# A hyena filter computed ahead of the first modulation rows instead of inside the input projection

### What is the reference?

```python
def _hyena_filter(L, p):
    ...
    hdn = jnp.sin(freq * (feats @ p['hy_w1'].astype(F32) + p['hy_b1'].astype(F32)))
    hdn = jnp.sin(freq * (hdn @ p['hy_w2'].astype(F32) + p['hy_b2'].astype(F32)))
    filt = (hdn @ p['hy_w3'].astype(F32)).reshape(L, 2, HY_WIDTH)
    ...
    return filt * decay[:, None, :]

def _long_conv(u, filt, bias):
    ...
    taps = jnp.concatenate([filt[:, 0], jnp.zeros((1, HY_WIDTH), F32), filt[:0:-1, 1]], axis=0)
    kf = jnp.fft.rfft(taps, n=2 * L, axis=0)
    uf = jnp.fft.rfft(u, n=2 * L, axis=1)
    y = jnp.fft.irfft(uf * kf[None], n=2 * L, axis=1)[:, :L]
    return y + u * bias

def _layer(x, xc, c_act, cctx_act, p, rope, last):
    mod = (c_act @ p['w_mod'] + p['b_mod'])[:, None, :]
    sh1, sc1, g1, sh2, sc2, g2 = jnp.split(mod, N_MOD, axis=-1)
    ...
    h = _modulate(_rmsnorm(x, p['norm1_g']), sh1, sc1)
    ...
    proj = h @ p['w_in']
    ...
```

### What does the change do?

All steps of the filter of layer 0 leave the projection and go to the head. PE makes the first argument before the sums of squares, the second after them, then the four tap products and the five spectra into PSUM banks of their own, and waits for DVE to have copied the spectra out before it begins the modulation rows. The filter's weights and tables and the forward table `c_fwd` are loaded before the modulation weights. The scratch tiles of the two layers' filters are apart.

```diff
@@ sync
             sp.dma_start(x_nat[:, 2:4, :], ctx_in[0].rearrange("(t p) d -> p t d", p=P)).then_inc(x_full, 16)
+            load_small(0)
+            sp.dma_start(c_fwd[:], k_fwd).then_inc(fwd_full, 16)
             load_wdt(0)
             for m in range(6):
                 load_first_mod(m)
...
             for s in range(RING):
                 load_in(0, s)
-                if s == 1:
-                    load_small(0)
-            for dst, src in ((t_mask, k_sq[:, 4:6, :]), (c_fwd, k_fwd), (c_inv, k_inv), (c_rope, k_rope)):
+            for dst, src in ((t_mask, k_sq[:, 4:6, :]), (c_inv, k_inv), (c_rope, k_rope)):
@@ tensor
                 if l == 0:
+                    t_h = t_args[0][2]
+                    pe.wait_ge(hyw_full, 16 * 9)
+                    p.sig(mm(ps[0:64, 6, 0:L], t_w1[0:33, :], t_feats[0:33, :], start=True, stop=True), "filt_psum")
                     for k in range(KD):
                         stat(k, T)
+                    p.after("sine_ready")
+                    p.sig(mm(ps[0:64, 7, 0:L], t_w2[0:64, :], t_h[0:64, 0, :], start=True, stop=True), "filt_psum")
                     pe.wait_ge(small_full, 16 * SMALL_LOADS)
...
                     p.sig(last, "vec_transposed")
+                    p.after("sine_ready")
+                    for t in range(2):
+                        for j in range(2):
+                            last = mm(ps[:, 2 * t + j, :], t_h[0:64, 1, t * P:(t + 1) * P], t_w3[0:64, j * 512:(j + 1) * 512],
+                                      start=True, stop=True)
+                    p.sig(last, "filt_psum")
+                    p.after("taps_ready")
+                    pe.wait_ge(fwd_full, 16)
+                    for b, col, src in ((0, 0, t_sum), (1, P, t_sum), (2, 4 * P, t_diff), (3, 3 * P, t_diff), (7, 5 * P, t_sum)):
+                        for t in range(2):
+                            last = mm(ps[:, b, :], c_fwd[:, t, col:col + P], src[:, t, :], start=(t == 0), stop=(t == 1))
+                    p.sig(last, "spectra_psum")
                     p.after("cact_ready")
+                    p.after("spec_ready")
 
                     for m in range(MODS_FIRST):
                         first_mod_rows(m)
@@ tensor, at_piece (the same kind of lines leave in_piece)
-                    if l == 0 and s == S_SINE0:
-                        pe.wait_ge(hyw_full, 16 * 9)
-                        p.sig(mm(ps[0:64, ACC, 0:L], t_w1[0:33, :], t_feats[0:33, :], start=True, stop=True), "filt_psum")
-                    if l == 0 and s == S_SINE1:
-                        p.after("sine_ready")
-                        p.sig(mm(ps[0:64, ACC, L:2 * L], t_w2[0:64, :], t_h[0:64, 0, :], start=True, stop=True), "filt_psum")
-                    if l == 0 and s in (S_TAPS, S_TAPS + 1):
-                        filter_taps(2 * (s - S_TAPS))
-                    if l == 0 and s in (S_SPEC, S_SPEC + 1, S_SPEC + 2):
-                        filter_spectrum(2 * (s - S_SPEC))
-                    if l == 0 and s == S_SPEC + 3:
-                        p.after("spec_ready")
@@ scalar
                     act.preload_act_table(ACT.Silu)
+                    sine(0, 0)
                     p.after("vec_transposed")
...
                     p.sig(A(cact[:, :, 1], vecT[:, 0, V_CC:V_CC + 8], ACT.Silu), "cact_ready")
+                    sine(0, 1)
@@ vector
                 if l == 0:
+                    argument(0, 0, ps[0:64, 6, 0:L])
+                    argument(0, 1, ps[0:64, 7, 0:L])
                     p.after("cact_ready")
...
+                    p.after("filt_psum")
+                    for t in range(2):
+                        for j in range(2):
+                            p.link(TT(t_filt[:, t, j * 512:(j + 1) * 512], ps[:, 2 * t + j, :], t_decay[:, t, :], ALU.mult))
+                    p.settle()
+                    p.chain(V.memset(t_filt[0:1, 0, 512:1024], 0.0))
+                    p.link(TT(t_sum[:], t_filt[:, :, 0:512], t_filt[:, :, 512:1024], ALU.add))
+                    p.link(TT(t_diff[:], t_filt[:, :, 0:512], t_filt[:, :, 512:1024], ALU.subtract))
+                    p.settle()
+                    p.sig(TT(t_sum[0:1, 0, :], t_sum[0:1, 0, :], t_hyb[0:1, :], ALU.add), "taps_ready")
+                    p.own("taps_ready")
+                    p.after("spectra_psum")
+                    V.tensor_copy(spec[:, 0:4, :], ps[:, 0:4, :])
+                    p.sig(V.tensor_copy(spec[:, 4, :], ps[:, 7, :]), "spec_ready")
                     p.after("first_mods")
                     read_mod(0, 0, 16)
```

More of the change, by code:

```diff
@@ L81 @@
 S_SQUARES, S_ROOTS, S_ROPE = 21, 23, 24
-S_SINE0, S_SINE1, S_TAPS, S_SUMS, S_SPEC = 1, 4, 6, 8, 9
 V_SINE0, V_SINE1, V_TAPS = 6, 9, 12
@@ L248, in backbone @@
         qkT = at("qkT", 132, [4, 5, P])
-        t_filt, t_sum, t_diff = at("t_filt", 104, [2, D]), at("t_sum", 112, [2, 512]), at("t_diff", 116, [2, 512])
+        t_filt, t_sum, t_diff = at("t_filt", 88, [2, D]), at("t_sum", 96, [2, 512]), at("t_diff", 100, [2, 512])
         t_mod = at("t_mod", 104, [4, 512])
@@ L256, in backbone @@
         t_w3, t_decay = at("t_w3", 156, [D]), at("t_decay", 160, [2, 512])
-        t_arg, t_k, t_h = at("t_arg", 172, [L]), at("t_k", 173, [L]), at("t_h", 174, [2, L])
+        t_args = [(at(f"t_arg{i}", kb, [L]), at(f"t_k{i}", kb + 1, [L]), at(f"t_h{i}", kb + 2, [2, L])) for i, kb in enumerate((164, 172))]
         t_w1, t_w2, t_feats = at("t_w1", 168, [HD]), at("t_w2", 168.25, [HD]), at("t_feats", 168.5, [L])
@@ L287, in backbone @@
         m_used = sem("m_used")
-        sq_full, consts_full, x_full = sem("sq_full"), sem("consts_full"), sem("x_full")
+        sq_full, consts_full, x_full, fwd_full = sem("sq_full"), sem("consts_full"), sem("x_full"), sem("fwd_full")
         small_full, hyw_full = sem("small_full"), sem("hyw_full")
@@ L687, in _ @@
                     p.after("spec_ready", 5)
+                t_h = t_args[1][2]
                 def cum_rows(h):
@@ L789, in in_piece @@
                 def in_piece(s):
[L792 to L795, removed]
                     if state_at(s) is not None:
@@ L1104, in modulate_h, with sine @@
                     p.sig(ins, "h_hi_ready")
-            def sine(i):
+            def sine(l, i):
+                t_arg, _, t_h = t_args[l]
                 p.after("arg_ready")
@@ L1169, in _ @@
                         if 2 <= k < 7:
-                            act.wait_ge(S["spectra_psum"], 5 + k - 1)
+                            act.wait_ge(S["spectra_psum"], 1 + k - 1)
                             p.sig(A(spec[:, k - 2, :], ps[:, (0, 1, 2, 3, 7)[k - 2], :], ACT.Copy), "spec_ready")
@@ L1209, in _ @@
                         p.sig(A(xbc[:, 2 * idx:2 * idx + 2, 0:wide], xbc[:, 2 * idx:2 * idx + 2, 0:wide], ACT.Silu), "conv_ready")
[L1210 to L1213, removed]
                     if s == S_DT:
@@ L1386, in _ @@
                             if l == 0 and v in (V_SINE0, V_SINE1):
-                                sine(int(v == V_SINE1))
+                                sine(1, int(v == V_SINE1))
                             if r == 0 and f > 0:
@@ L1490, in argument @@
             def argument(l, i, src):
+                t_arg, t_k, _ = t_args[l]
                 p.after("filt_psum")
@@ L1598, in _ @@
                         p.sig(TS(dtr[:], dt[:], 1e-37, None, ALU.max), "dt_floor")
[L1599 to L1602, removed]
+                    if l == 0 and s == 3:
+                        dve.wait_ge(consts_full, 48)
                         p.link(V.tensor_copy(maskb[:], t_mask[:]))
@@ L1605, in _ @@
                         p.settle()
[L1606 to L1624, removed]
                     if s == S_CUMS:
```

### What did one profiled run look like?

The page is one execution under the profiler, slowest core; times in us unless marked ns, Lnnn a source line. Parts: engine busy times, 40 slices in busy tenths (PEclk is TensorE's granted clock), DMA queues, the critical chain, the costliest instruction groups (busy, mean ns, idle before and its releaser), DMA issues. The chain is left out here.

```text
span 1504.2 us, 19677 instructions
## 1 busy us (share of the span) xinstructions
PE 1362.3 (91%) x8356; PEld 1087.5 (72%) x8356; DVE 696.3 (46%) x1108; ACT 541.1 (36%) x890; POOL 1.7 (0%) x8
## 2 busy tenths in 40 slices
PE   5799999988978789999999999989995877899997
PEld 2476787766646567777777778748895656899996
DVE  0544244665445645342222223355477546555554
ACT  4442423552033333222212222245455233544442
POOL 0000000000000000000000000000000000000000
PEclk9799999999989999999999999999998999999998
DMA  9442333432101114545555542213342102365652
GB/s 296 154 138 83 112 94 104 141 112 70 42 1 29 29 56 144 160 140 168 168 168 165 161 145 90 85 41 99 89 122 84 58 27 60 124 183 183 183 180 84
DMA packets 171615, 172.02 MB, mean 114 GB/s; under 512 B 9572, under 2 KB 169990, under 8 KB 171528
## 3 DMA queue, kind: packets, MB, share of 16 engines
q1 hardware_dynamic: 169684, 170.41, 36.7%
q10 hardware_dynamic: 1844, 0.36, 0.1%
HBM read 169.69 MB, written 1.05 MB: 114 GB/s over the span
## 5 line engine op out<-in xcount | busy, mean ns | idle before, releaser
L1448 DVE TENSOR_TENSOR w_lo<-w_raw,w_hi 128x1024 fp32r<-128x1024 f32 (+1 forms) x220 | 264.2, 1203 | 309.4 <-ACT w_hi L1136 308.8
L575 PE MATMUL ps<-h_hi,w_hi 128*128 128x512 f32 (+1 forms) x960 | 340.8, 355 | 0.5 <-ACT gate L1393 0.5
L1136 ACT ACTIVATE w_hi<-w_raw 128x1024 fp32r<-128x1024 f32 (+1 forms) x220 | 228.4, 1041 | 306.0 <-DMA w_raw<-in_w_gu_dram 117.2
L577 PE MATMUL ps<-h_hi,w_lo 128*128 128x512 f32 (+1 forms) x960 | 330.3, 344 | 0.0
L576 PE MATMUL ps<-h_lo,w_hi 128*128 128x512 f32 (+1 forms) x960 | 329.9, 344 | 0.0
L575 PEld LDWEIGHTS ps<-h_hi,w_hi 128*128 128x128 f32 x960 | 183.9, 192 | 44.7 <-issue 26.2
L575 PE MATMUL ps<-f_hi,w_hi 128*128 128x512 f32 (+1 forms) x544 | 192.7, 354 | 18.9 <-DVE xT L1754 9.0
L577 PEld LDWEIGHTS ps<-h_hi,w_lo 128*128 128x128 f32 x960 | 183.6, 191 | 22.1
L576 PEld LDWEIGHTS ps<-h_lo,w_hi 128*128 128x128 f32 x960 | 183.9, 192 | 18.8
L577 PE MATMUL ps<-f_hi,w_lo 128*128 128x512 f32 (+1 forms) x544 | 185.1, 340 | 0.0
L576 PE MATMUL ps<-f_lo,w_hi 128*128 128x512 f32 (+1 forms) x416 | 140.9, 339 | 0.0
(11 more groups left out here) (271 smaller groups left out, 1677.6 us busy)
## 6 DMA issues: line engine op xcount, KB each, us to landing
w_raw<-in_w_gu_dram SPq DMA_DIRECT2D x88, 512.0 KB, 3.6
m_raw<-in_w_mod_dram SPq DMA_DIRECT2D x80, 512.0 KB, 4.9
w_raw<-in_w_in_dram SPq DMA_DIRECT2D x60, 512.0 KB, 4.0
w_raw<-in_w_down_dram SPq DMA_DIRECT2D x32, 512.0 KB, 3.4
m_first<-in_w_mod_dram SPq DMA_DIRECT2D x8, 1024.0 KB, 13.5
w_raw<-in_w_out_dram SPq DMA_DIRECT2D x16, 512.0 KB, 3.4
w_raw<-in_w_down_dram SPq DMA_DIRECT2D x16, 384.0 KB, 3.0
w_raw<-in_w_out_dram SPq DMA_DIRECT2D x16, 256.0 KB, 3.9
```

What stands on the lines that cost most here:

```text
L575: mm(o, w_hi[:, i % RING, w], hi[:, 0:n], start=first and k == 0, stop=False)
L577: last = mm(o, w_lo[:, i % RING, w], hi[:, 0:n], start=False, stop=final and k == nk - 1)
L1136: A(w_hi[:, i % RING, w], w_raw[:, i % RING, w], ACT.Copy).then_inc(w_hi_done, 1)
L1448: TT(w_lo[:, i % RING, w], w_raw[:, i % RING, w], w_hi[:, i % RING, w].bitcast(F32), ALU.subtract).then_inc(w_lo_done, 1)
```

### How fast was the old version?

| | before |
|---|---|
| median of three runs | 1509.84 us (1509.21 to 1511.72) |
| the profiled execution | 1506.25 us, span 1504.2 us |
| PE busy | 1362.3 us (91%) |
| DVE busy | 696.3 us (46%) |
| ACT busy | 541.1 us (36%) |
| mean DMA rate | 114 GB/s |

### What was predicted before the run?

The prediction took PE to bound the projection of layer 0 and a chain across engines to bound its head. 28.5 us added less 20.5 removed made 8 us slower: 1517.5 us, 8 times in 10 between 1511 and 1523.

### What happened to the run time?

Change in run time: +0.93%.

| | before | changed |
|---|---|---|
| median of the timed runs | 1509.53 us (1508.84 to 1511.72, 4 runs) | 1521.85 us (1520.76 to 1525.69, 4 runs) |
| the profiled execution | 1506.25 us, span 1504.2 us | 1521.55 us, span 1519.8 us |
| PE busy | 1362.3 us (91%) | 1372.9 us (90%) |

The ratio is 1.0093 with a 95% interval of 1.0073 to 1.0112: 14 us slower, 11 to 17. The same kernel run again beside the kernel before gave 1.0083 (1.0056 to 1.0111).

What follows compares the result with a forecast made beforehand.

Steps and rivals of the forecast that it cites:

- the forecast of 8 us: Whole kernel: 28.5 us added in the head less 20.5 us removed from the projection of layer 0, 8 us slower.
- The head grows by 28 to 29 us: Head of layer 0: filter steps nearly all in series before the modulation rows, turn done at 75 against 46.3 us.
- the single terms: Head of layer 0: taps 6.5 us, ten spectrum matmuls 10.5, modulation rows about 9.5, among others.
- PE stands at half clock for the taps and part of the spectra: Head of layer 0: PE, mostly idle before, runs at 1.2 GHz; taps 6.5 us (4.3 at full), spectra 10.5 (8.5).
- The projection returns 20.5 us: Projection of layer 0, bound by PE: removed tap products, argument products, spectra and waits are saved in full, 20.5 us.
- The rest of the program is only shifted: Behind the projection of layer 0: not stated; the sum has no term for this stretch.
- The later arrival of the weights hides behind the longer head: Head of layer 0: modulation weights arrive some 4.5 us later (1.6 MB at 349 GB/s), hidden by the longer chain.
- The strongest way to the other side: Full clock through taps, spectra, rows: head grows only 20 us, projection returns 22, 1508 us; no separate chance given.

### Why was the prediction right in its mechanism and short in its size?

The main cause of the slowdown is the series of dependent steps that the change puts in front of the first modulation rows: in the profiled execution the modulation is read 28.9 us later (75.26 against 46.35 us) while the projection, relieved of the filter, is only 19.6 us shorter. Most of it is the spectra. With the five spectra alone put back into the projection, and the loads left in their new order, the kernel ran at 1.0016 times the kernel before (0.9998 to 1.0033) instead of 1.0093 and 1.0083, and was 1.2 us behind at the end of the filter's old places instead of 9.3.

What failed in the forecast of 8 us is its account of the work that the change leaves alone. The sum took all of it as unchanged, in the projection and behind it, and the traces of the changed kernel came out 3.6 (second) and 7.3 us (first) slower than that. The steps one by one:

- The head grows by 28 to 29 us, and the rows end and are turned by 75: right in the first trace (28.9), and 1.6 to 2.6 us short in a second (30.6), where part of the spectra and the turn ran at a lower clock. In the first trace the single terms came out close, too: taps 7.2 for 6.5, spectra about 11 for 10.5, rows 8.8 for 9.5.
- PE stands at half clock for the taps and part of the spectra: right. The windows from 32 to 52 us had a granted clock of 0.50. With PE kept busy by added matmuls in its waits the taps took 3.70 instead of 7.19 us and the head was 6.7 us shorter. The Trainium skill's page "TensorE: Matmul & The Clock Gate", section "What's actually happening", has the throttled clock as the default state that activity releases, and these rows agree: 0.50 where PE had waited 4.03 and 6.33 us, 1.00 from 56 to 60 us after it had been at work.
- The projection returns 20.5 us: the step that failed in the second execution. The sum took the filter's own matmuls and waits there as the gain and all other work as unchanged. It returned 19.6 us in the first execution, where a wait of 1.4 us for the next modulation weights was new, and 17.0 in the second, where 16 us of unchanged work had a mean granted clock of 0.68 instead of 0.79 and one wait for ACT was 1.53 us instead of 0.70. The balance at that point was therefore 9.3 and 13.6 us, not 8.
- The rest of the program is only shifted: the step that failed in the first execution. The prediction does not say it, but its sum had no term for what lies behind the projection, and so put it at nothing without a reason. The first profiled execution of the changed kernel lost 6.4 us more there, 2.0 and 3.9 of them around the two attentions; a second one lost 0.1. The filter is not needed for the larger part. A kernel that had only a delay of 8.2 us added to the head lost 7.8 more by the end in its trace, with the mean granted clock at 0.91 instead of 0.97 in the last attention; one with 9.9 us ended 9.2 behind. So this part goes with where the low clock falls, varies from run to run, and is no fixed cost of the filter. The 2.0 us around the attention of layer 0 came in no kernel that left the filter in the projection; their cause stays open.
- The later arrival of the weights hides behind the longer head: right for the changed kernel, whose rows wait for no load. It was not small by itself: with the load order alone changed the head grew by 6.0 us and the kernel ran at 1.0054 times the one before, because there the rows did wait for the weights.
- The time was given as 1517.5 us with a range of 1511 to 1523. The median of 1521.85 lies in it, but the ratio says 14 us slower (11 to 17) where 8 were forecast. The strongest way to the other side, a clock that stays full through the head, did not come about; even with PE kept busy the kernel was slower than before (1.0050, 1.0022 to 1.0078).

Open: how much of the distance from 9.3 to 14 us comes back on average and how much is scatter. Two traces of the changed kernel had 9.3 and 13.6 us at the end of the projection and 15.7 and 13.7 at the end of the program. The two differ in one wait and in where the low clock fell, not in the program. What makes it fall in one place in one run and not in the next is not shown.

### What carries over to other kernels?

Work without a dependence on the data is free only where it fills an engine's idle time and nobody waits for it; a chain through three engines put ahead of the critical start costs its whole latency, and what it frees later is only its busy time and its waits on the engine that bounds that stage. Here PE had a wait of 6 us, and a chain of about 30 was placed into it; the same matmuls spread among independent ones cost 17 to 20. Where the banks are the reason for the order, the long part (here the spectra) is the one to leave where it can overlap.

### What did the runs show of the hardware that was not expected?

- Runs of one unchanged kernel on one chip ranged from 1496.6 to 1513.6 us (29 runs of the kernel before), with a mean granted clock of 0.967 in the fastest and 0.956 to 0.957 in the slowest three. A difference of 8 us between two single traces of such a kernel proves nothing; where each instance of one repeated instruction starts (here the splitting of a weight piece on DVE) showed which stage it came from.
- At one place the low clock came whole or not at all. In four of the seven profiled executions besides the kernel before, the same part of layer 1's attention took 4.1 to 4.3 us more than before, with a mean granted clock of 0.87 over 40 us; in the other three it took less than 0.1 more, with 1.00. Two of the four left the filter in the projection.
- The Trainium skill's page "TensorE: Matmul & The Clock Gate", section "What's actually happening", says that the gate's window does not start with the kernel, and that the same kernel can show a different number of slow matmuls from run to run. The two executions of the changed kernel agree: the same first spectra took 5.74 us in one and 6.59 in the other.
- Waiting 4.2 us for loads made the matmuls behind them slower as well: the turn of the modulation took 6.99 instead of 4.53 us, with a granted clock of 0.50, and the head was 6.0 us longer in all.
